# The fifth modulation part moves from a down stage to the V tiles of the first two retention heads

**Profile.** How to read it: one execution, slowest core, us unless ns; L and a number is a source line. 1 busy time by engine, 2 the same in 40 slices (tenths; PEclk the granted TensorE clock), 3 DMA queues, 4 the chain that set the end, 5 groups by cost and what they waited for, 6 DMA issues and landing times.

```text
span 1894.6 us, 27239 instructions
## 1 busy us (share of the span) xinstructions
PE 1860.0 (98%) x11143; PEld 1670.9 (88%) x11143; DVE 904.8 (48%) x1682; ACT 623.4 (33%) x884; POOL 122.3 (6%) x145
## 2 busy tenths in 40 slices
PE   6999999999999999999999999999999999999998
PEld 5778987699978999888999999997788998899987
DVE  5416455665633565345442343436246563365633
ACT  4333233553311333244322222233235332233312
POOL 4101110010000000021000000000000000000002
PEclk8999999999999999999999999999999999999999
DMA  9934632723353222223222321326621322332221
GB/s 275 343 136 82 75 117 78 265 80 89 111 199 90 67 66 89 67 85 119 82 78 73 106 66 48 116 92 228 199 62 45 89 66 70 86 82 73 66 89 56
DMA packets 191971, 204.09 MB, mean 108 GB/s; under 512 B 8155, under 2 KB 157395, under 8 KB 188307
## 3 DMA queue, kind: packets, MB, share of 16 engines
q1 hardware_dynamic: 179075, 179.55, 31.4%
q0 software_dynamic: 4736, 12.66, 2.7%
q10 hardware_dynamic: 8080, 10.74, 1.7%
HBM read 190.28 MB, written 8.45 MB: 105 GB/s over the span
## 4 chain that ended last, share of the span: by engine, by line
PE 90%; DVE 5%; issue 2%; ACT 2%; DMA 1%; POOL 1%; SPq 0%; DVEq 0%; POOLq 0%
PE PJ L1963 42%; PE AT L1973 12%; PE PJ L1973 9%; PE PJ L2142 9%; PE PJ L2113 3%; PE AT L2017 2%; PE AT L1942 1%; PE AT L2337 1%; PE AT L2353 1%; PE PJ L2017 1%; DVE h_both L1351 1%; DVE uT L1334 1%; PE AT L2350 1%; PE AT L2292 1%; PE AT L2178 1%
## 5 line engine op out<-in xcount | busy, mean ns | idle before, releaser
L1963 PE MATMUL PJ<-h_both,w_high 128*128 128x320 f32 x3584 | 674.6, 310 | 0.0
L1963 PEld LDWEIGHTS PJ<-h_both,w_high 128*128 128x128 f32 x3584 | 562.4, 188 | 3.0 <-issue 1.7
L1779 DVE SCALAR_TENSOR_TENSOR sq<-PJ,cols,sq 128x127 f32<-128x127 f32 (+4 forms) x504 | 188.9, 431 | 237.4 <-ACT sq L1181 216.2
L1963 PE MATMUL PJ<-h_both,w_low 128*128 128x320 f32 x1280 | 291.8, 309 | 0.0
L1367 DVE TENSOR_TENSOR w_low<-ring,w_high 128x2048 fp32r<-128x2048 f32 (+1 forms) x64 | 142.1, 2221 | 167.4 <-ACT w_high L836 167.4
L1963 PEld LDWEIGHTS PJ<-h_both,w_low 128*128 128x128 f32 x1280 | 213.7, 188 | 0.0
L836 ACT ACTIVATE w_high<-ring 128x2048 fp32r<-128x2048 f32 (+1 forms) x64 | 118.7, 1855 | 204.9 <-PE PJ L1973 140.0
L2142 PE MATMUL PJ<-w_high,h_both 128*128 128x256 f32 (+1 forms) x672 | 160.2, 329 | 0.0
L1381 DVE TENSOR_TENSOR ring_low<-ring,w_high 128x2048 fp32r<-128x2048 f32 x37 | 84.6, 2287 | 130.6 <-ACT w_high L854 129.6
L1181 ACT ACTIVATE sq<-PJ,cols 128x640 f32<-128x640 f32 x80 | 70.9, 886 | 183.9 <-PE PJ L1963 183.9
L2142 PEld LDWEIGHTS PJ<-w_high,h_both 128*128 128x128 f32 x672 | 114.4, 190 | 15.6 <-issue 4.3
(11 more groups left out here) (331 smaller groups left out, 2654.1 us busy)
## 6 DMA issues: line engine op xcount, KB each, us to landing
ring<-in_ffn_w_up SPq DMA_DIRECT2D x88, 512.0 KB, 5.0
ring<-in_ret_w_in SPq DMA_DIRECT2D x24, 1024.0 KB, 7.7
ring<-in_ffn_w_down SPq DMA_DIRECT2D x40, 512.0 KB, 4.7
hT<-in_ada_w SPq DMA_DIRECT2D x14, 1024.0 KB, 7.2
ring<-in_ml_w_in SPq DMA_DIRECT2D x12, 1024.0 KB, 13.6
xT<-in_ada_w SPq DMA_DIRECT2D x11, 1024.0 KB, 7.0
turn<-in_ada_w SPq DMA_DIRECT2D x8, 1024.0 KB, 6.7
ring<-in_ret_w_out SPq DMA_DIRECT2D x6, 1024.0 KB, 5.0
```

Source lines behind the costliest of these rows:

```text
L1779: ins = v.scalar_tensor_tensor(o, z, scalar, o, ALU.mult, ALU.add)
L1963: ins = pe.matmul(PJ[:, s, b, 0:HALF], w[:, at + k * step:at + k * step + P], x[:, k, b * HALF:(b + 1) * HALF], start=(k == 0 and n == 0), ...
```

**Starting point.**

| what | value |
|---|---|
| time, median of 3 | 1897.79 us (1896.31 to 1897.87) |
| profiled execution, span | 1894.6 us |
| TensorE busy | 1860.0 us (98%) |
| VectorE / ScalarE / GpSimd busy | 904.8 / 623.4 / 122.3 us |
| share of TensorE in the chain that ended last | 90% |
| moved by DMA | 204.09 MB, mean 108 GB/s |

**Task.**

```python
def modulation(cond, w, b):
    mod = jax.nn.silu(cond) @ w + b
    return [m[:, None, :] for m in jnp.split(mod, 6, axis=-1)]
...
    for i in range(DEPTH):
        sh1, sc1, g1, sh2, sc2, g2 = modulation(cond, ada_w[i], ada_b[i])
        u = rmsnorm(x, norm_gain[i, 0]) * (1 + sc1) + sh1
        ...
            y, S = retention_mixer(u, ret_w_in[j], ret_decay[j], ret_norm[j], ret_w_out[j], st_S[:, j], grid)
        x = x + g1 * rmsnorm(y, norm_gain[i, 1])
        u = rmsnorm(x, norm_gain[i, 2]) * (1 + sc2) + sh2
        f = conv_ffn(u, ffn_w_up[i], ffn_conv[i], ffn_conv_b[i], ffn_w_down[i], grid)
        x = x + g2 * rmsnorm(f, norm_gain[i, 3])
```

**Modification.** The eight steps, the copy and the turn of part five leave the first down stage of layer 0. They are put behind the second to fifth V tile of the first retention group, two steps behind each, and the turn between the two halves of the last V unit. Four buffers (three in `hT`, one in `row_mem`) take the place of two; the copied row goes to `sq`. The second bank of the part is now `AT`. VectorE adds the bias behind the rotation, and TensorE waits for that before the first scores. GpSimd writes the factor row behind the last head and not ahead of the gap products of layer 0.

```diff
+        gap_at = hT[:, 4:14, :].rearrange("p a t -> p (a t)")
+        gap_units = (gap_at[:, UNIT:2 * UNIT], gap_at[:, 2 * UNIT:3 * UNIT],
+                     row_mem[:, 0:2, :].rearrange("p s m -> p (s m)"), gap_at[:, 0:UNIT])
+        gap_rows = sq[:, 0, 0:512]
...
-        GAP_AT = {0: (0, 1), 3: (2, 3), 6: (4, 5), 9: (6, 7)}
+        GAP_STEPS = {1: (0, 1), 2: (2, 3), 3: (4, 5), 4: (6, 7)}
...
             def load_gap(k):
...
+                if k == 2:
+                    sp.wait_ge(xs_ready, 2 * CH)
+                if k >= 4:
+                    sp.wait_ge(gap_made, k - 3)
+                sp.dma_start(gap_units[k % 4], ada_unit(P_GAP, k)).then_inc(gap_full[k % 4], 16)
...
                     load_v(0)
+                    for k in range(3):
+                        load_gap(k)
                     sp.wait_ge(led_out, 2)
+                    load_gap(3)
                     swap()
+                    load_gap(4)
                     load_gates(0)
+                    for k in range(5, KT):
+                        load_gap(k)
                     load_qk(1)
...
-                        if ahead:
-                            load_gap(0)
-                            load_gap(1)
...
-                    pool.wait_ge(factor_ready, 5)
-                    write_rows(2, 0, post_a[:, 0, :, :])
...
                     pool.wait_ge(o_full, CH * A_HEADS + B_HEADS)
+                    pool.wait_ge(factor_ready, 5)
+                    write_rows(2, 0, post_a[:, 0, :, :])
                     pool.wait_ge(row_out, 160)
...
+                        if led and c == CH - 1:
+                            ada_row_out(P_GAP)
                     high_unit(0, 2)
...
-                        if part == 0 and layer == 0 and n == 2:
-                            ada_row_out(P_GAP)
...
                                         ALU.add).then_inc(rope_ready, 1)
+                        if first:
+                            modulate(P_GAP)
+                            v.wait_ge(row_out, 64)
+                            post_factor(1, 0)
+                            v.tensor_copy(wait_here[:, :], eps[:, :]).then_inc(factor_ready, 1)
                         low_unit(0)
...
+            def gap_step(k):
+
+                if k == 0:
+                    pe.wait_ge(ada_row, P_GAP)
+                    pe.wait_ge(led_out, 2)
+                pe.wait_ge(gap_full[k % 4], 16 * (k // 4 + 1))
+                for j in range(4):
+                    ins = pe.matmul(ada_out(P_GAP, j, k), silu(k), gap_units[k % 4][:, j * 512:(j + 1) * 512],
+                                    start=(k == 0), stop=(k == KT - 1))
+                ins.then_inc(gap_made, 1)
...
                         value_tile(PJ[:, s, 0, 0:DV], c, w_high[0], ring_low[2]).then_inc(made[2], 1)
...
+                        for k in GAP_STEPS.get(c, ()) if led else ():
+                            gap_step(k)
...
                         ins = value_tile(PJ[:, s, c, 0:DV], c, w_high[1], ring_low[3])
+                        if led and c == 0:
+                            ada_turn(P_GAP)
...
                         pe.wait_ge(rope_ready, ron.add())
+                        if led:
+                            pe.wait_ge(mod_ready, P_GAP + 1)
...
-                            if part == 0 and layer == 0:
-                                for k in GAP_AT.get(CH * n + c, ()):
-                                    if k == 0:
-                                        pe.wait_ge(pj_free[0], free[0].now())
-                                    early_step(GAP_N + k, P_GAP, k)
-                                if n == 3 and c == 0:
-                                    ada_turn(P_GAP)
...
-                        if layer == 0:
-                            pe.wait_ge(mod_ready, P_GAP + 1)
```

More of the change, by code:

```diff
@@ L219, in hybrid_step @@
         pre_rows = (row_mem[:, 1, :], row_mem[:, 2, :])
-        gap_places = (y_tok[:, 0:4, WIDE:2 * WIDE], y_tok[:, 0:4, 0:WIDE])
         lead_high_ml = [act[:, 4:8, :].rearrange("p a t -> p (a t)")[:, 0:UNIT] for act in (act_high, act_low)]
@@ L259, in hybrid_step @@
         TURN_BANKS = (AT[:, 1, :], AT[:, 3, :])
-        ADA_BANKS = ((AT[:, 1, :], AT[:, 0, :]),) * 3 + ((AT[:, 0, :],) * 2, (PJ[:, 0, 1, :],) * 2, (AT[:, 1, :], AT[:, 0, :]))
+        ADA_BANKS = ((AT[:, 1, :], AT[:, 0, :]),) * 3 + ((AT[:, 0, :],) * 2, (AT[:, 1, :], AT[:, 0, :]), (AT[:, 1, :], AT[:, 0, :]))
         ring_full = [sem(f"ring_full{s}") for s in range(SLOTS)]
@@ L272, in hybrid_step @@
         early_full, early_made = [sem("early_full0"), sem("early_full1")], [sem("early_made0"), sem("early_made1")]
+        gap_full, gap_made = [sem(f"gap_full{n}") for n in range(4)], sem("gap_made")
         early_more = [sem("early_more0"), sem("early_more1"), sem("early_more2"), sem("early_more3")]
@@ L319, in hybrid_step @@
         P_START, P_EARLY, P_OUT, P_GAP, P_TURN = 0, (1, 2), 3, 4, 5
-        GAP_N = 2 * KT + KT
-        GAP_AT = {0: (0, 1), 3: (2, 3), 6: (4, 5), 9: (6, 7)}
+        GAP_STEPS = {1: (0, 1), 2: (2, 3), 3: (4, 5), 4: (6, 7)}
         OUT_STEPS = {0: 1, 2: 2, 3: 3, 5: 4, 6: 5, 8: 6, 9: 7}
@@ L324, in hybrid_step @@
         OUT1_UNITS = 8
-        TURN_N = GAP_N + KT
+        TURN_N = 2 * KT + KT
         OUT1_N = TURN_N + KT - len(OUT1_SLOT)
@@ L564, in _ @@
                     if kind == "down":
-                        ahead = layer == 0 and first == 0
-                        if ahead:
-                            load_gap(0)
-                            load_gap(1)
                         for n, (nh, k0, nk) in enumerate(LAST_UNITS[int(first > 0)]):
-                            if ahead and n >= 3:
-                                load_gap(2 * n - 4)
-                                load_gap(2 * n - 3)
                             sp.wait_ge(l_split[n % 2], splits[n % 2].add())
@@ L867, in ada_row_out @@
                 elif part == P_GAP:
-                    a.wait_ge(early_made[1], (GAP_N + KT) // 2)
+                    a.wait_ge(gap_made, KT)
                 elif part == P_TURN:
@@ L871, in ada_row_out @@
                 a.wait_ge(ada_done, part)
-                a.activation(ada_rows, ADA_BANKS[part][0], ACT.Copy).then_inc(ada_row, 1)
+                a.activation(gap_rows if part == P_GAP else ada_rows, ADA_BANKS[part][0], ACT.Copy).then_inc(ada_row, 1)
             def start_row_out(c):
@@ L1809, in last_down @@
                                 v.tensor_copy(y_tok[:, c, nh * WIDE:(nh + 1) * WIDE], PART_BANKS[0][nh][c]).then_inc(bank_read, 1)
[L1810 to L1814, removed]
                         if part == 1 and n == 2:
@@ L1934, in early_step @@
                 else:
-                    places = ((h_units[:, n % 2, :],) if n < GAP_N else
-                              [gap_places[n % 2][:, j, :] for j in range(4)] if n < TURN_N else (turn[n % 2],))
+                    places = ((h_units[:, n % 2, :],) if n < TURN_N else (turn[n % 2],))
                     pe.wait_ge(early_full[n % 2], 16 * late_full(n))
@@ L1950, in ada_turn @@
                 for t in range(4):
-                    ins = pe.transpose(ADA_BANKS[part][1][:, t * P:(t + 1) * P], ada_rows[:, t * P:(t + 1) * P], ident)
+                    ins = pe.transpose(ADA_BANKS[part][1][:, t * P:(t + 1) * P],
+                                       (gap_rows if part == P_GAP else ada_rows)[:, t * P:(t + 1) * P], ident)
                 ins.then_inc(ada_done, 1)
```

**Predicted.** The prediction took TensorE to bound the kernel before and after the change. Its terms, -8.8 + 8.3 + 1.5 = +1.0 us, gave 1898.8 us, no change, with a range of 1893.5 to 1903.5 us.

**Outcome.** Change in run time: +0.51%.

| what | before | after |
|---|---|---|
| time, median | 1897.83 us (1896.31 to 1898.09) | 1906.86 us (1906.37 to 1908.05) |
| profiled execution, its own time / span | 1896.31 / 1894.6 us | 1906.37 / 1904.6 us |
| first down stage of layer 0 | 76.79 us | 68.03 us |
| V tiles of the first group, to the first product behind the scores | 29.51 us | 40.71 us |
| from the run ahead of the first step of part six to the run behind its fifth | 25.65 us | 32.90 us |

The change makes the kernel slower: ratio 1.0051, 95% interval 1.0036 to 1.0065. The last three rows are differences of start times in the chain that ended last: 528.13 to 604.92, 893.85 to 923.36 and 1308.14 to 1333.79 us before; 528.46 to 596.49, 885.39 to 926.10 and 1310.89 to 1343.79 us after. They hold nearly all of the 10.0 us between the spans: -8.8, +11.2 and +7.2 us.

The account below looks back on a forecast made before the run.

Parts of the forecast that it names:

- Taking part five out of the first down stage gives back 8.8 us: First down stage of layer 0: 76.80 us falls to layer 1's 68.00; 8.4 us products and turns, the rest short wait.
- The V tiles are no idle place, and the same products cost 8.3 us there: V tiles of first retention group: TensorE busy 27.90 of 27.90 us, so moved products and turns add about 8.3 us.
- The sixth step waits 1.5 us for its unit, behind two gate units: Part five among the V tiles: units landed about 918 us, sixth step near 915 us, 1.5 us of waiting counted.
- VectorE's new wait and the gate split behind it cost nothing: Behind the rotation: VectorE's three operations are short, and the gate weights' split should still come before it is needed.
- The row write behind the last head is harmless, since it is done before its reader: Factor row write behind the last head: should still be done before its reader; no time counted for it.
- the strongest way to a slower time: Loads queue behind one another, exchange and rotation come late, TensorE waits 6 us: 1903.3 us; chance of over 0.2% slower 0.23.

**Why the prediction was wrong.**

The forecast was no change, 1898.8 us; the kernel took 1906.86 us, 9.0 us more than before, beyond the range of 1893.5 to 1903.5 us. The main cause is one small write that the change moved: GpSimd's write of the fifth part's factor row to DRAM. Of the steps of the forecast:

- *Taking part five out of the first down stage gives back 8.8 us.* Right: the stage went from 76.8 to 68.0 us, the time of the same stage in layer 1. The products and turns themselves are 8.4 us of it; the rest was called a short wait, but TensorE was busy for all of that stage, so the other 0.4 us are not explained.
- *The V tiles are no idle place, and the same products cost 8.3 us there.* Right in kind, 0.3 us short: with the loads in good order the stage is 8.6 us longer than before. TensorE had no wait there to fill, so moving the work from one full place to another gains nothing.
- *The sixth step waits 1.5 us for its unit, behind two gate units.* The cause is right, the size about 1 us short: the wait was 2.4 us, and the stage cost 2.6 us more than with the unit loaded ahead of the gates. The forecast put the unit's landing at about 918 us and the step near 915 us, which is 3 us apart, and counted half of that without a reason. On that scale (the kernel after is 8.5 us ahead there) TensorE was ready for the step at 915.6 us and the unit was in at 917.9 us: both times were right, and only the wait between them was not.
- *VectorE's new wait and the gate split behind it cost nothing.* Right: no wait of TensorE for either is in the trace.
- *The row write behind the last head is harmless, since it is done before its reader.* This is the step that failed. It asked only who reads the row, and put the write at nothing in the sum. No engine's wait for the row itself held up TensorE, and yet the late write cost 7.2 us in the profiled execution, through the loads beside it.

Of the strongest way to a slower time that the forecast named, loads queueing behind one another did occur, with the 2.4 us above; the delay of the exchange and the rotation did not.

The main cause is the place of the row write. Two writes of 4 KB, in pieces of 4 bytes by their access pattern, now go out behind the last head, when the units of part six and the reload of x are loaded and TensorE is about to need them. Before, they went out in the first down stage; there they held loads back too (four loads of weights took 9.8 us to land, and 4.5 us when the write alone was taken out), but TensorE was busy throughout.

Four runs, each beside the kernel before on the same chip, show it. With the write alone put back to an early place, the changed kernel was 2.0 us slower than the kernel before, and not 9.0 us (1898.76 us against 1896.79 us). With the write alone moved in the kernel before, it took 6.8 us more. An extra write in that place, with all reads on time, cost 9.9 us. The same extra 8 KB in pieces of 64 bytes cost nothing measurable (1897.05 us against 1896.96 us).

The chain of effects is in the traces. While the write was outstanding, the reload moved at 29 GB/s in its first 3.5 us (31 to 46 GB/s for 10 us with the extra write), where it had moved at 276 GB/s in its first 4 us and then at 406. It landed 15.0 us after its issue and not 8.9 us, so most of it still had to move when the third unit of part six was issued. The unit took 12.2 us where it had taken 7.5 us. TensorE waited 5.5 us where it had waited 0.7 us, and then ran 5.5 us at a granted clock of 0.50, which is the other 2.5 us. The 1 MB of spread reads, which wait for the write, came 15 us late too; made late alone, they cost 2.6 us. How the 7.2 us divide between held reload and late reads in the changed kernel was not separated.

The Trainium skill, "DMA: Bandwidth & Descriptors", section "Specifications", states that below 512 bytes a transfer becomes a read-modify-write and is not at line rate. The runs agree that 4-byte pieces are dear, but pieces of 64 bytes are below that bound as well and cost nothing here. Whether the count of the pieces (2048 against 128) or their size makes the difference was not tried. Nor was a write in wide pieces that is still outstanding when a load is issued: the one that was tried landed 8.7 us after its issue, 0.3 us behind the reload's. What happens inside the DMA engines while the reload stands still is not shown by any run; the trace has next to no traffic on any queue for 6.5 us, with the write outstanding and, in the last 2.8 us of it, the reload issued.

The Trainium skill, "TensorE: Matmul & The Clock Gate", in the part on the clock gate, describes the gate as one of two states, half and full clock; the trace agrees, with 0.50 behind the idle 5.5 us and 1.00 before it and after.

With the row written early and the sixth unit of part five loaded ahead of the gate units, the changed kernel took 1896.74 us against 1896.96 us (ratio 0.9990 to 1.0009): without its two faults the move is worth nothing measurable, as 8.8 us less in one stage and 8.6 us more in another say.

**What to carry to other kernels.**

When a small transfer is moved, ask not only whether its reader can wait but what else is loaded while it is outstanding, above all when it goes out in 4-byte pieces: here it held back a load of 2.5 MB on another queue. In its old place it had held loads back as well, unseen, because TensorE did not wait for them. Order loads by the time at which their reader needs them; the bytes were the same, and one unit loaded ahead of two others was worth 2 us. Work moved from one stage in which the engine is full to another such stage changes nothing by itself, so such a change must be judged by what it does to the waits.

**What the runs showed of the hardware.**

- A GpSimd-issued write of 2 x 4 KB in 4-byte pieces took 9.6 to 15.4 us to land in three of the kernels (medians of its two transfers). A 2.5 MB load that ScalarE's queue issued meanwhile moved at 29 GB/s for 3.5 us in one kernel and at 31 to 46 GB/s for 10 us in another. Loads of 512 KB that SyncE's queue issued 2 us behind it took 9.8 us to land, and 4.5 us without it. Loads on SyncE's queue that were under way when the write was issued moved on at 246 to 477 GB/s in most half microseconds.
- The same 8 KB in 128 pieces of 64 bytes landed in 8.7 us, and the same load, issued 0.3 us before that, ran at 261 GB/s in its first 4 us and then at 410, as without the write (276 and 406).
- A wait of 5.5 us cost 2.5 us more behind it: one step of eight products took 1.89 us where it had taken 1.04 us and the run of twelve behind it 4.61 us where it had taken 2.94 us, with the granted clock at 0.50.
